# A decoder layer with 32 experts: output adds and stores ahead of the question about further passes

## The diff under test

The last scatter's four products raise `acc_full` one by one. VectorE adds each bank to the residual as it is signalled, into a buffer `out_sb` of its own, and SyncE stores each piece from there; both do so ahead of reading `count` and of the loop. The same adds and stores stand again inside the loop, for passes that run, with waits that keep a later pass from overwriting what is still being stored or read. TensorE's drain behind the loop is gone.

```diff
--- before.py
+++ after.py
@@ -205,6 +205,7 @@
         top, topf, topw = at(14, TT, 8), at(14.25, TT, 8), at(14.5, TT, 8)
 
         h2 = at(0, TT, D)
+        out_sb = at(155, TT, D)
         h2T = at(32, KD, SEQ)
         onehot = at(8, TT, 2 * SLOTS)
         onehot_w = at(9, 2, TT, 2 * SLOTS)
@@ -295,6 +296,7 @@
         resid_ready = sem("resid_ready")
         comb_ready, combT_full, combT_ready = sem("comb_ready"), sem("combT_full"), sem("combT_ready")
         out_ready, out_done = sem("out_ready"), sem("out_done")
+        again_stored = sem("again_stored")
 
         landed = [sem(f"landed{s}") for s in range(UNITS)]
         used = sem("used")
@@ -471,6 +473,15 @@
                                                          if FIRST_UNIT[2, x] + W2_UNITS <= u - UNITS))
                 feed(u)
 
+            def store_outputs(p):
+
+                for t in range(TT):
+                    for n in range(2):
+                        sp.wait_ge(out_ready, p * (2 * TT) + (2 * t + n + 1))
+                        sp.dma_start(out[P * t:P * t + P, 512 * n:512 * n + 512],
+                                     out_sb[:, t, 512 * n:512 * n + 512]).then_inc(out_done, 16)
+
+            store_outputs(0)
             sp.wait_ge(count_ready, 1)
             most = sp.value_load(count[0:1, 0:1], min_val=0, max_val=SEQ)
             with sp.Fori(1, PASSES) as p:
@@ -499,11 +510,9 @@
                         first_again(e + 1)
                         second_again(e)
                     second_again(EXPERTS - 1)
-            for t in range(TT):
-                for n in range(2):
-                    sp.wait_ge(out_ready, 2 * t + n + 1)
-                    sp.dma_start(out[P * t:P * t + P, 512 * n:512 * n + 512],
-                                 xres[:, t, 512 * n:512 * n + 512]).then_inc(out_done, 16)
+                    store_outputs(p)
+                    sp.wait_ge(out_done, (p + 1) * (16 * 2 * TT))
+                    sp.sem_inc(again_stored, 1)
             sp.wait_ge(out_done, 16 * 2 * TT)
 
 
@@ -1260,14 +1269,16 @@
                     if r in between:
                         between[r]()
 
-            def scatter(eg, par, c):
+            def scatter(eg, par, c, final=False):
 
                 pe.wait_ge(y_ready, eg + (c + 1))
                 for t in range(TT):
                     for h in range(2):
-                        mm(acc[t][h], scT[SLOTS * h:SLOTS * h + SLOTS, par, P * t:P * t + P],
+                        ins = mm(acc[t][h], scT[SLOTS * h:SLOTS * h + SLOTS, par, P * t:P * t + P],
                            y_sb[SLOTS * h:SLOTS * h + SLOTS, :], start=False, stop=False,
                            skip_group_check=True)
+                        if final:
+                            ins.then_inc(acc_full, 1)
 
             def moe(p, first_pass):
                 eg0 = p * EXPERTS
@@ -1341,16 +1352,15 @@
                     pair(p * 16 + 15, last=True)
                 second_matrix(eg0, EXPERTS - 1, EXPERTS - 1 if first_pass else None,
                               {3: lambda: scatter(eg0, 0, EXPERTS - 2)}, actT_last, H0)
-                scatter(eg0, 1, EXPERTS - 1)
+                scatter(eg0, 1, EXPERTS - 1, final=True)
 
             moe(0, True)
             pe.wait_ge(count_ready, 1)
             most = pe.value_load(count[0:1, 0:1], min_val=0, max_val=SEQ)
             with pe.Fori(1, PASSES) as p:
                 with pe.If(most > p * SLOTS):
+                    pe.wait_ge(out_ready, 2 * TT * p)
                     moe(p, False)
-
-            pe.drain().then_inc(acc_full, 1)
 
 
         @block.vector
@@ -1802,17 +1812,24 @@
                     pair(i * 2, i + p * 16)
                 pair(30, p * 16 + 15, last=True)
 
+            def outputs(p, first_pass):
+
+                if not first_pass:
+                    dve.wait_ge(out_done, p * (16 * 2 * TT))
+                for t in range(TT):
+                    for n in range(2):
+                        c = slice(512 * n, 512 * n + 512)
+                        dve.wait_ge(acc_full, p * (2 * TT) + (2 * t + n + 1))
+                        V.tensor_tensor(out_sb[:, t, c], acc[t][n], xres[:, t, c], ALU.add).then_inc(out_ready, 1)
+
             moe(0, True)
+            outputs(0, True)
             dve.wait_ge(count_ready, 1)
             most = dve.value_load(count[0:1, 0:1], min_val=0, max_val=SEQ)
             with dve.Fori(1, PASSES) as p:
                 with dve.If(most > p * SLOTS):
                     moe(p, False)
-            dve.wait_ge(acc_full, 1)
-            for t in range(TT):
-                for n in range(2):
-                    v = xres[:, t, 512 * n:512 * n + 512]
-                    V.tensor_tensor(v, acc[t][n], v, ALU.add).then_inc(out_ready, 1)
+                    outputs(p, False)
 
 
 _NAMES = ['x', 'mem', 'positions', 'attn_norm_g', 'mem_norm_g', 'w_in', 'b_gate',
```

## What the kernel has to compute

```python
def moe_ffn(h, w_router, b_router, w1, b1, w2, b2):
    t = h.reshape(-1, d)
    logits = (t @ w_router + b_router).astype(f32)
    top_vals, top_idx = lax.top_k(logits, TOP_K)
    top_w = jax.nn.softmax(top_vals, axis=-1)
    comb = jnp.sum(jax.nn.one_hot(top_idx, N_EXPERTS, dtype=f32) * top_w[..., None], axis=1)
    out = jnp.zeros((t.shape[0], d), f32)
    for e in range(N_EXPERTS):
        hid = t @ w1[e] + b1[e]
        x_glu = jnp.minimum(hid[:, ::2], SWIGLU_LIMIT)
        x_lin = jnp.clip(hid[:, 1::2], -SWIGLU_LIMIT, SWIGLU_LIMIT)
        act = x_glu * jax.nn.sigmoid(SWIGLU_ALPHA * x_glu) * (x_lin + 1.0)
        y = act @ w2[e] + b2[e]
        out = out + comb[:, e:e + 1] * y.astype(f32)
    return out.astype(h.dtype).reshape(bsz, seq, d)
...
        x = x + merged @ w_out[l]
        x = x + moe_ffn(rmsnorm(x, ffn_norm_g[l], NORM_EPS), w_router[l], b_router[l],
                        w_mlp1[l], b_mlp1[l], w_mlp2[l], b_mlp2[l])
    return x
```

## Where the time went without the edit

| what | us |
|---|---|
| median of 3 runs | 1294.54 (1294.03 to 1296.06) |
| the profiled execution's own time | 1294.85 |
| its span in the profile | 1293.1 |
| PE (TensorE) busy | 1230.8 (95%) |
| share of the 16 DMA engines, weight queue q1 | 85.8% |

### One profiled run, no edit

The page is one execution under the profiler, slowest core; times in us unless marked ns, Lnnn a source line. Parts: engine busy times, 40 slices in busy tenths (PEclk is TensorE's granted clock), DMA queues, the critical chain, the costliest instruction groups (busy, mean ns, idle before and its releaser), DMA issues.

```text
span 1293.1 us, 14834 instructions
## 1 busy us (share of the span) xinstructions
PE 1230.8 (95%) x6225; PEld 567.5 (44%) x6225; DVE 288.8 (22%) x697; ACT 203.1 (16%) x402; POOL 92.6 (7%) x184
## 2 busy tenths in 40 slices
PE   8999999999999999999999999898989999898986
PEld 5446887888543333333433333333333323232321
DVE  2997216413221011110111101010201101010101
ACT  3114537600110011010110101010000101010100
POOL 1474810000000000000000000000000000000000
PEclk9999999999998999999999999999999999999998
DMA  9831518365869999999999999999999999999994
GB/s 298 291 130 67 152 27 287 118 264 180 363 255 400 396 425 425 425 427 426 426 426 424 427 425 424 425 424 427 426 425 426 425 427 426 424 425 425 425 425 176
DMA packets 70888, 453.94 MB, mean 351 GB/s; under 512 B 14734, under 2 KB 16840, under 8 KB 38056
## 3 DMA queue, kind: packets, MB, share of 16 engines
q1 hardware_dynamic: 70688, 452.96, 85.8%
q10 hardware_dynamic: 136, 0.03, 0.0%
HBM read 449.70 MB, written 1.05 MB: 349 GB/s over the span
## 4 chain that ended last, share of the span: by engine, by line
PE 56%; DMA 30%; DVE 8%; SPq 2%; ACT 2%; issue 1%; POOL 1%; PEldq 0%; DVEq 0%; POOLq 0%; ACTq 0%; PEld 0%
DMA arena<-in_w_mlp 29%; PE ps L1217 23%; PE ps L1050 10%; PE ps L1252 8%; PE ps L1191 4%; PE ps L1268 3%; DVE arena L1389 3%; PE ps L1132 2%; SPq L408 2%; PE ps L1229 1%; PE ps L1237 1%; DVE sq L1389 1%; PE ps L1292 1%; SPq L439 1%; PE ps L907 1%
## 5 line engine op out<-in xcount | busy, mean ns | idle before, releaser
L1217 PE MATMUL ps<-arena 128*64 128x512 f32 x2048 | 472.3, 601 | 23.9 <-DMA arena<-in_w_mlp 22.5
L1217 PEld LDWEIGHTS ps<-arena 128*64 128x64 f32 x2048 | 138.1, 137 | 305.8 <-issue 267.5
L1252 PE MATMUL ps<-arena 128*64 128x512 f32 x1024 | 232.5, 598 | 15.6 <-DMA arena<-in_w_mlp 15.6
L1763 DVE TENSOR_SCALAR arena<-ps 128x512 f32<-128x512 f32 x32 | 22.1, 691 | 772.7 <-PE ps L1229 772.7
L1050 PE MATMUL ps<-arena 128*128 128x256 f32 x704 | 155.4, 380 | 1.0 <-ACT arena L705 0.9
L1252 PEld LDWEIGHTS ps<-arena 128*64 128x64 f32 x1024 | 70.2, 137 | 164.1 <-issue 142.0
L1050 PEld LDWEIGHTS ps<-arena 128*128 128x128 f32 x704 | 132.6, 190 | 21.5 <-issue 4.1
L907 PE MATMUL ps<-arena 128*128 128x512 f32 x224 | 96.7, 592 | 0.0
L1191 PEld LDWEIGHTS ps<-arena 128*128 128x128 f32 x512 | 59.5, 192 | 24.3 <-issue 24.3
L1191 PE MATMUL ps<-arena 128*128 128x128 f32 x512 | 65.3, 281 | 0.0
L907 PEld LDWEIGHTS ps<-arena 128*128 128x128 f32 x224 | 42.3, 190 | 51.9 <-issue 51.9
(11 more groups left out here) (207 smaller groups left out, 656.7 us busy)
## 6 DMA issues: line engine op xcount, KB each, us to landing
arena<-in_w_mlp SPq DMA_DIRECT2D x192, 2048.0 KB, 40.1
arena<-in_w_in SPq DMA_DIRECT2D x10, 2048.0 KB, 7.8
arena<-in_w_mem_kv SPq DMA_DIRECT2D x2, 2048.0 KB, 12.4
arena<-in_w_br_swa SPq DMA_DIRECT2D x2, 2048.0 KB, 12.3
arena<-in_w_out SPq DMA_DIRECT2D x2, 2048.0 KB, 8.7
arena<-in_w_in SPq DMA_DIRECT2D x2, 1024.0 KB, 10.1
arena<-in_w_br_ssm SPq DMA_DIRECT2D x1, 2048.0 KB, 7.6
arena<-in_w_br_mem SPq DMA_DIRECT2D x1, 2048.0 KB, 7.9
```

The lines of the kernel that those rows point to most:

```text
L1217: ins = mm(ps[SLOTS * h:SLOTS * h + SLOTS, H0 + n, :], hgT[:, k, SLOTS * par:SLOTS * par + SLOTS], w[:, 512 * q:512 * q + 512], start=(k = ...
L1252: ins = mm(ps[SLOTS * o:SLOTS * o + SLOTS, b, :], src[:, 2 * (q // 2) + i, SLOTS * (q % 2):SLOTS * (q % 2) + SLOTS], w[:, 512 * o:512 * o ...
```

## Timing with the edit

New time over old: 0.9977, so close to no change.

| | kernel before | kernel with the change |
|---|---|---|
| median of 8 runs each, us | 1294.0 (1292.17 to 1296.06) | 1290.42 (1289.02 to 1293.78) |
| ratio, 95% interval | | 0.9977 [0.9966, 0.9987] |
| profiled execution's own time and span, us | 1294.85, 1293.1 | 1290.46, 1288.7 |

What follows compares the result with a forecast made beforehand. The end was taken as bound by one serial chain through TensorE's skipped passes, adds and stores. After the change SyncE and TensorE end near 1287.8, plus 0.5 us closing: span about 1288.2, time predicted 1289.7 us, range 1288.2 to 1292.6.

Steps and rivals of the forecast that it cites:

- The cause: Kernel's end: the adds' signal stands behind TensorE's loop, so 4.8 us of the path is skipping of passes.
- The saving: Whole kernel: span about 1288.2 us, 4.9 us less, taking the time from 1294.5 to 1289.6.
- the start of the first add: VectorE at the end: released by the products, the first add can start near 1281.8 instead of 1287.88.
- the stretch from there to the end: Adds, stores and SyncE's loop: first add near 1281.8, last add near 1284.4, loop near 1287.7, span about 1288.2.
- The four issues: SyncE's stores: the last one issued near 1284.4, as the last add ends.
- SyncE's question behind the stores: SyncE's loop, formerly hidden behind the weights, comes onto the path: 3.0 us, from 1284.7 to near 1287.7.
- the landing: Last store: issued near 1284.4, landing near 1286.7, before SyncE's loop ends.
- The parallel end of TensorE and SyncE: Closing of the span: both engines' loops end near 1287.8, TensorE's unmoved at 1287.84, then 0.5 us to close.
- The way to a slower end: SyncE's loop: three branches of 3.81 us each would give about 1301, one 1293.3; chance of slower 0.02.

## Review

### Why the prediction was right, and where its terms were off

**The cause, predicted and shown.** The prediction said that before the change the adds waited for TensorE's sequencer to go through three skipped passes, and that a signal ahead of them takes this off the path. Taking this wait off the path is the main cause of the measured 3.0 us (0.9977 [0.9966, 0.9987]). The adds start 1.16 us after the last scatter's first product, where they started 6.79 us after it. Moving one signal ahead of the loop and nothing else shortened the tail from 12.0 to 9.1 us; keeping the new buffer and the new order but leaving the signal behind the loop lengthened it to 13.0 us and made the kernel slower (1.0018 [1.0006, 1.003]). One signal for each product in place of one for all lets the adds start 0.9 us sooner still (1.15 against 2.03 us after the first product). Here the tail is the time from the last scatter's first product to the end of the span; below, an engine's question is its reading of `count` with the loop over further passes.

**The time.** 1289.7 us was predicted, in a range of 1288.2 to 1292.6; 1290.42 was measured. The saving was forecast as 4.9 us. The span of the profiled execution fell by 4.4, but 0.7 of that lies ahead of the last scatter, whose start moved by 3.0 us over six profiles; the change doesn't explain it. So the tail gave 3.7: the saving was over-sized by 1.2 us. That the time came nearer, within 0.7 us, is in part luck: the kernel before took 1294.0 us over 8 runs, 0.5 less than the 1294.54 that the forecast started from.

**What was mis-sized** is the start of the first add and, more, the stretch from there to the end. The adds came 5.63 us earlier (6.79 less 1.16), 0.45 less than the forecast's 6.08, since the first add starts 1.16 us after the first product and not 0.7. From the first add to the end of the span it takes 7.15 us (1281.55 to 1288.7), where the forecast had 6.4 (1281.8 to 1288.2): another 0.75. Against the 5.22 before the change (1287.88 to 1293.1), 1.93 us are given back:

- The four issues end 3.37 us after the first add's start instead of 2.84, because one store's issue took 1.08 us. The prediction took the 0.34 us of before for each. That is 0.53 us.
- SyncE's question behind the stores took 3.3 us (1285.0 to 1288.3) with 0.4 us to close, where before 2.4 us passed from the end of the last issue, over its landing, to the end of the span. That is 1.4 us. The prediction had this loop on the path, at 3.0 us; the read of `count` in it took 0.77 us there and 0.49 when it was asked early. The prediction had the last store landing 1.0 us ahead of this loop's end, 2.2 us after its issue. It landed after 3.5 us, near 1288.0, only 0.3 us ahead. So the landing was mis-sized too, by 1.3 us, and without SyncE's loop most of the 1.4 us would still have been lost to it.

With all questions left out, the tail is 6.4 us and 5.25 us pass from the first add to the end, the 5.22 of before. So the whole 1.9 us that was given back is the price of the questions. With SyncE's and VectorE's asked early as before and only TensorE's loop beside the stores, the tail is 7.5 us. So, by one profile of each kernel, 0.8 us belong to asking behind the stores (with the buffer of its own, which was not tried apart), and 1.1 us to stores that issue and land more slowly while TensorE's loop runs.

**The parallel end of TensorE and SyncE** was predicted for both near the same time. SyncE ended alone, at 1288.3; TensorE was through its loop at 1287.0, 6.6 us after the first product against 6.8 before.

**The way to a slower end**, a long branch on SyncE like TensorE's, did not come: SyncE's branches took 0.05 us each, behind the stores as before. Only the first of TensorE's three took long, 3.6 us, the others 0.22 to 0.23. On that the Trainium skill, "Runtime: NRT & Kernel Launch", Instruction fetch mechanics, says that a taken branch to a place outside the instructions that are held has to wait for a DMA fetch. The trace agrees for TensorE: an instruction packet of 16 KB moved from 1282.68 to 1283.56 us, inside this branch (1281.5 to 1285.1, so it went on for 1.5 us more), and no instruction packet moves in the tail with the loops left out.

**What stays open.** Why one issue took 0.93 to 1.08 us was not tried by itself. It appears in both kernels with four signals ahead of TensorE's loop. It appears neither where the stores come behind that loop, nor where there is no loop, nor with one signal ahead of the loop, where the stores ran beside TensorE's first branch too; so that branch alone doesn't explain it. In both kernels the slow issue was the second store's. It began while a 16 KB instruction packet was moving and ended 0.4 us after it (1283.95 after 1283.56 with the change, 1284.41 after 1284.04 with four signals and the questions asked early). With one signal that packet had ended (1283.88) before the second store was issued at 1283.96, though the first store, issued beside it, took only 0.38 us. That the slow issue waits for the packet fits these three profiles and is not shown.

### What to carry to other kernels

A signal that others wait for belongs to the instruction that completes the data, ahead of any loop or branch of the same engine: here that was worth 5.6 us of waiting, though no pass of the loop ran. What the engine that ends last does behind its stores is then on the path; SyncE's question was free when asked while weights were still streaming, and asking behind the stores cost about 0.8 us at the end. After moving work to the end, subtract from the expected gain what the work that now runs beside it costs: of 5.6 us, 1.9 were given back.

### What the hardware showed beyond the prediction

Transfers beside skipped loops were slow. With no loop beside them, as before the change and with the loops left out, each 256 KB store issued in 0.33 to 0.38 us and landed 2.1 to 2.3 us later. In the other four kernels instruction packets moved among the stores, and the last store landed after 3.1 to 4.1 us; with the change one issue took 1.08. TensorE's loop is not needed for the late landing: with the signal put back behind that loop, only VectorE's and SyncE's loops ran beside the stores, and the last one still landed after 3.1 us.

The clearest case is the kernel with one signal ahead of TensorE's loop and nothing else changed. Fifteen of the last store's sixteen completions came by 1287.44 us, the last alone at 1289.28, 4.1 us after the store's issue. Its share, 16 KB, began to move at 1287.74, as a 16 KB instruction packet ended (1286.51 to 1287.76). That the packet kept one DMA engine from its share fits this timing and was not isolated: the records don't name a packet's engine, and no run took away the packet alone.
